# Inverse root mean square moved from GpSimd to VectorE in a two-block transformer kernel

## Chip, cores, metric

The kernel runs on one core of one Trainium2 chip. The metric is the device time of one execution in microseconds, the median of several. One core has TensorE (PE), VectorE (DVE), ScalarE (ACT), GpSimd (POOL) and SyncE (SP), each with an instruction queue of its own that runs in order; they wait for each other by semaphores.

## What is computed

Two blocks over 256 tokens of width 1024, all in fp32. The first block has two layers of an adaptive-norm convolution and pooling mixer; the second has two transformer layers, one with sparse attention ("nsa") and one with differential attention ("diff"), each between two FFNs. What matters here is the norm, which comes ten times, eight of them ahead of a matmul stage and two on a stage's output:

```python
def rms_norm(x, g):
    y = xf * lax.rsqrt(jnp.mean(xf * xf, axis=-1, keepdims=True) + NORM_EPS)
    return (y * g)

# first block, twice
h = rms_norm(x, g_pre[l]) * (1.0 + scale) + shift
...
x = x + gate * rms_norm(y, g_post[l])
# second block, twice
x = x + 0.5 * swiglu(rmsnorm(x, ffn1_norm[layer]), ffn1_w_in[layer], ffn1_w_out[layer])
hn = rmsnorm(x, mix_norm[layer])
...
x = x + y
x = x + 0.5 * swiglu(rmsnorm(x, ffn2_norm[layer]), ffn2_w_in[layer], ffn2_w_out[layer])
```

## The kernel before

Tokens are kept as two tiles `tt` of 128 partitions by 1024 columns: `x` is the residual stream, `xn` the normalised copy. Weights stream from HBM in chunks of 1 MB through three slots `raw`. SyncE issues a load (L369, L398 for x) when VectorE has released the slot (`raw_done`). ScalarE rounds a chunk to a high part `whi` (L565), VectorE takes the difference `wlo` (L841) and releases the slot, and TensorE multiplies with three matmuls per tile (high by high, high by low, low by high: L1369 to L1371, L1385 to L1387, L1402 to L1404). Three slots of `whi` and `wlo` are ahead of TensorE. In the first block there are also chunks of the modulation weights, which VectorE sums by itself (L855, L858, L862).

Between two matmul stages everything is in series, tile by tile. VectorE adds the stage's output to `x` (`residual`, L914, the instruction is L920) and counts up `x_ready`. ScalarE squares a tile with an accumulator, so that `stat` holds the mean square (`sumsq`, L572, L576; in the first layer L633), and counts up `ss_ready`. GpSimd makes the inverse root: one instruction adds the epsilon (`ms`, L455), one raises to the power -0.5 (`rs`, L456), and `rs_ready` counts up (`inverse_rms`, L450). VectorE multiplies `x` by `rs` into `xn` (`normalise`, L893, L897). TensorE transposes `xn` by 8 instructions per tile (`turn`, L1345, L1350). ScalarE and VectorE evict the features to `hT_hi` and `hT_lo` (`to_features`, L580 and L900; L590 and L907; in the first block L587, L1019, L1020), and the first matmul of the next stage waits for the first two of eight.

A layer of the first block ends otherwise: ScalarE squares the stage's output in PSUM (L654), VectorE multiplies it by the gate (L1067), and with GpSimd's root it is added to `x` (L1071). Behind layer 0 three small instructions of the next modulation follow (L983 to L985). VectorE's own function `rsqrt` (L878) makes an inverse root from a bit trick and three Newton steps, in eight dependent instructions for one column; each waits for the one before it. It is used for the norms of heads, once for a single column on 60 partitions (L1268).

GpSimd's queue holds, in order: constants, 20 small loads, `inverse_rms` for layer 0, pooling and convolution, the output's `inverse_rms`, the same for layer 1, the first FFN's roots, the attention masks (L501 to L526) and the roots of the remaining five norms.

The boundaries in the order of the program: start-up into layer 0, layer 0 to layer 1, layer 1 to the first FFN, first FFN to the nsa stage, nsa output to the second FFN, second to third FFN, third FFN to the diff stage, diff output to the fourth FFN. The first of them is called start-up in the text, the other seven boundaries.

Of the kernel before, what the change touches and what calls it, by code (L numbers as in the profile page):

```python
# [10 lines left out]
ACT = mybir.ActivationFunctionType  # L11
AX = mybir.AxisListType

P = 128
T = 256
TT = T // P
D = 1024
KD = D // P
EPS = 1e-6
# [106 lines left out]
def two_blocks_kernel(nc, a, out):  # L126
    ctx = ExitStack()
    with ctx:
        def sb(name, shape, dt=F32):
            return ctx.enter_context(nc.sbuf_tensor(name, shape, dt))  # L130

        def sem(name):
            return ctx.enter_context(nc.semaphore(name))
# [34 lines left out]
        gq = sb("gq", [P, 2])  # L168
        gsub = sb("gsub", [P, 1])
        stat = sb("stat", [P, 64])  # L170
        ms = sb("ms", [P, 4])
        power = sb("power", [P, 1])
        rs = sb("rs", [P, 64])
        nt0 = sb("nt0", [P, 64])
        nt1 = sb("nt1", [P, 64])
# [68 lines left out]
        gate_sb = sem("gate_sb")  # L244
        x_ready = sem("x_ready")
        ss_ready = sem("ss_ready")
        rs_ready = sem("rs_ready")
        xn_ready = sem("xn_ready")
        turned = sem("turned")
        feat_hi = sem("feat_hi")  # L250
# [157 lines left out]
        def _(pool):  # L408
            steps = Tally(pool_step)

            def step(ins):
                pool.wait_ge(pool_step, steps.add(ins))

            step(nc.gpsimd.memset(power[:, :], -0.5))
            step(nc.gpsimd.memset(ident[:, :], 0.0))
            step(nc.gpsimd.affine_select(out=ident[:, :], in_=ident[:, :], compare_op=ALU.not_equal, fill=1.0,
                                         base=0, pattern=[[-1, P]], channel_multiplier=1))
# [29 lines left out]
            assert n_params == N_PARAMS  # L447


            def inverse_rms(n_ss, at=0):  # L450

                for tt in range(TT):
                    pool.wait_ge(ss_ready, n_ss + tt + 1)
                    mean = ms[:, at + tt:at + tt + 1]
                    step(nc.gpsimd.tensor_scalar(mean, stat[:, at + tt:at + tt + 1], EPS, None, ALU.add))  # L455
                    nc.gpsimd.tensor_tensor(rs[:, at + tt:at + tt + 1], mean, power[:, :], ALU.pow)\  # L456
                      .then_inc(rs_ready, 1)

            step(nc.gpsimd.iota(dist[:, :], pattern=[[-1, T]], base=P, channel_multiplier=1,
                                allow_small_or_imprecise_dtypes=True))  # L460
            step(nc.gpsimd.iota(dist_c[:, :, :], pattern=[[P, TT], [-16, NCMP]], base=-31, channel_multiplier=1,
# [1 line left out]
            def pooling(l):  # L463

                p0 = pf[:, 16:20, :]
                src, dst = p0, pool_a
                for g, d in enumerate((1, 2, 4, 8)):
                    step(nc.gpsimd.tensor_copy(dst[:, g:4, 0:d], src[:, g:4, 0:d]))
                    step(nc.gpsimd.tensor_tensor(dst[:, g:4, d:T], src[:, g:4, d:T], src[:, g:4, 0:T - d], ALU.add))
                    src, dst = dst, (pool_b if dst is pool_a else pool_a)  # L470

                for g, w in enumerate(WINDOWS):
                    sv = (pool_a if g % 2 == 0 else pool_b)[:, g, :]
                    step(nc.gpsimd.tensor_tensor(sv[:, 0:16], sv[:, 0:16], count_fix[:, g, :], ALU.mult))
                    step(nc.gpsimd.tensor_scalar(sv, sv, 1.0 / w, None, ALU.mult))
                    step(nc.gpsimd.tensor_tensor(pool_b[:, g, :], sv, p0[:, g, :], ALU.subtract))
                pool.sem_inc(pooled_ready, 1)
# [11 lines left out]


            for l in range(2):
                inverse_rms(4 * l)
                pool.wait_ge(colsd_ready, 2)
                pool.wait_ge(proj_ready, 12 * l + 2)
                pooling(l)
                pool.wait_ge(proj_ready, 12 * l + 6)
                conv(l)
                inverse_rms(4 * l + 2, at=2)
            inverse_rms(8)
            pool.wait_ge(x_ready, 4)  # L500
            for h in range(HQ):  # L501
                slope = 2.0 ** (-0.5 * (h + 1))
# [10 lines left out]
            for f in range(2):  # L513
# [10 lines left out]
            nc.gpsimd.affine_select(out=dist_c[:, :, :], in_=dist_c[:, :, :], compare_op=ALU.is_ge, fill=0.0,  # L524
                                    base=-31, pattern=[[P, TT], [-16, NCMP]],
                                    channel_multiplier=1).then_inc(bias_ready, 1)  # L526
            for n in range(10, 20, 2):
                inverse_rms(n)

# [17 lines left out]
        def _(act):  # L549
            steps = Tally(act_step)  # L550

            def step(ins):
                act.wait_ge(act_step, steps.value(steps.add(ins)))
# [18 lines left out]
            def sumsq(n_x):  # L572

                for tt in range(TT):
                    act.wait_ge(x_ready, 2 * n_x + tt + 1)
                    step(nc.scalar.activation(scratch[:, tt * D:(tt + 1) * D], x[:, tt, :], ACT.Square,  # L576
                                              scale=D ** -0.5, accum_out=stat[:, tt:tt + 1]))
                    act.sem_inc(ss_ready, 1)  # L578

            def to_features(f, dst, scale=None, shift=None):  # L580
# [47 lines left out]
            for l in range(2):  # L628

                if l == 0:  # L630
                    act.wait_ge(x_landed, 16)
                    for tt in range(TT):
                        step(nc.scalar.activation(scratch[:, tt * D:(tt + 1) * D], x[:, tt, :], ACT.Square,  # L633
                                                  scale=D ** -0.5, accum_out=stat[:, tt:tt + 1]))
                        act.sem_inc(ss_ready, 1)
                else:
                    sumsq(0)
                split_to(w_at[("in1", l, IN1_ORDER[0])])
                act.wait_ge(diag_ready, 1 if l == 0 else 4)
                to_features(l, hT_hi, scale=lambda kt: gain1[:, l, kt:kt + 1], shift=lambda kt: shift1[:, l, kt:kt + 1])  # L640
                for n, c in enumerate(IN1_ORDER):
                    w = w_at[("in1", l, c)]
                    split_to(w + LEAD)
                    func = ACT.Silu if c in (6, 7, 10, 11) else ACT.Copy
                    evict(n, w, proj[:, c * 512:(c + 1) * 512], func)
                act.wait_ge(gate_ps, l + 1)
                nc.scalar.activation(gate_row[:, :], acc[:, 4:6, :].rearrange("p b n -> p (b n)"), ACT.Copy)\  # L647
                  .then_inc(gate_sb, 1)
                for c in OUT1_ORDER[:3]:
                    split_to(w_at[("out1", l, c)] + LEAD)  # L650

                for tt in range(TT):
                    bank_complete(act, l, 2 * tt + 1)
                    step(nc.scalar.activation(scratch[:, tt * D:(tt + 1) * D],  # L654
                                              acc[:, 4 + 2 * tt:6 + 2 * tt, :].rearrange("p b n -> p (b n)"),
                                              ACT.Square, scale=D ** -0.5, accum_out=stat[:, 2 + tt:3 + tt]))
                    act.sem_inc(ss_ready, 1)
            ffn_x = {0: 1, 1: 3, 2: 4, 3: 6}
            gain_of = {0: A_F1, 1: A_F2, 2: A_F1 + KD, 3: A_F2 + KD}
# [58 lines left out]
            for n, c in enumerate(NSA_ORDER):  # L718
                w = w_at[("nsa", c)]
                split_to(w + LEAD)  # L720
                if n in (8, 9):

                    tt = n - 8
# [41 lines left out]
            def evict_heads(rnd, b):  # L765
# [14 lines left out]
                                      accum_out=stat[0:HKV * NCMP, 4:5]))  # L780
# [6 lines left out]
            for e in range(2):  # L787
# [3 lines left out]
                                     scale=colB[half, B_NK:B_NK + 1]).then_inc(cmp_sb, 1)  # L791
# [10 lines left out]
            for n in range(12):  # L802
                w = w_at[("diff", n)]
                split_to(min(w + LEAD, w_at[("diff", 11)]))
                if n in (8, 9):

                    tt = n - 8
# [5 lines left out]
            for b in (4, 6, 0, 2):  # L813
# [4 lines left out]
                                     scale=gcol).then_inc(qk_act, 1)  # L818
# [11 lines left out]
        def _(dve):  # L830
# [47 lines left out]
            def rsqrt(dst, src, n, inv_n, parts=P):  # L878


                h, u, v = (t[0:parts, 0:n] for t in (nt0, nt1, nt2))
                step(nc.vector.tensor_scalar(h, src, 0.5 * inv_n, 0.5 * EPS, ALU.mult, ALU.add))
                step(nc.vector.tensor_scalar(v.bitcast(I32), h.bitcast(I32), -0.5, float(SEED), ALU.mult, ALU.add))
                for i in range(3):
                    if n == 1:
                        step(nc.vector.scalar_tensor_tensor(out=u, in0=v, scalar=h, in1=v, op0=ALU.mult, op1=ALU.mult))
                    else:
                        step(nc.vector.tensor_tensor(u, v, v, ALU.mult))
                        step(nc.vector.tensor_tensor(u, u, h, ALU.mult))
                    step(nc.vector.scalar_tensor_tensor(out=dst if i == 2 else v, in0=u, scalar=-1.5, in1=v,  # L890
                                                        op0=ALU.add, op1=ALU.mult))

            def normalise(n_ss, tiles=range(TT)):  # L893

                for tt in tiles:
                    dve.wait_ge(rs_ready, n_ss + tt + 1)
                    nc.vector.tensor_scalar(xn[:, tt, :], x[:, tt, :], rs[:, tt:tt + 1], None, ALU.mult)\  # L897
                      .then_inc(xn_ready, 1)

# [106 lines left out]
            n_ss = 0  # L1006
            n_proj = 0
            for l in range(2):
# [56 lines left out]
                for tt in range(TT):  # L1065
                    dve.wait_ge(ss_ready, n_ss + tt + 1)
                    step(nc.vector.tensor_tensor(  # L1067
                        xn[:, tt, :], acc[:, 4 + 2 * tt:6 + 2 * tt, :].rearrange("p b n -> p (b n)"),
                        gate_row[:, :], ALU.mult))
                    dve.wait_ge(rs_ready, n_ss + tt + 1)  # L1070
                    nc.vector.scalar_tensor_tensor(out=x[:, tt, :], in0=xn[:, tt, :], scalar=rs[:, 2 + tt:3 + tt],  # L1071
                                                   in1=x[:, tt, :], op0=ALU.mult, op1=ALU.add).then_inc(x_ready, 1)
                n_ss += 2
# [126 lines left out]
            for n, c in enumerate(NSA_ORDER):  # L1200
# [23 lines left out]
                if n in (8, 9):  # L1224
                    tt = n - 8
# [73 lines left out]
            for n in range(12):  # L1299
                stream_to(w_at[("diff", min(n + LEAD, 11))])  # L1300
                if n in (8, 9):
                    tt = n - 8
# [463 lines left out]
```

## Time and profile before

| | |
|---|---|
| median of 3 executions | 1429.64 us (1419.90 to 1432.13) |
| the profiled execution | 1429.64 us, its span 1427.8 us |
| busy, of the span | PE 91%, DVE 61%, ACT 40%, POOL 11% |
| DMA | 236.93 MB at 166 GB/s, of which HBM reads 234.92 MB |
| granted TensorE clock, mean of the span | 0.948 |

Times in rows are microseconds from the start of the span. "PE" is a matmul, "PEld" a weight load. In the timeline a row is a start, a length, the engine, line, operation, tiles, and in brackets the idle time of the engine before it and who ended that.

### The profile page before, as it was taken

The numbers are of one execution on the slowest core, as the hardware profiler recorded it, in microseconds if no ns is written. First come the engines' busy times: TensorE is split into PE (matmuls) and PEld (weight loads), VectorE is DVE, ScalarE is ACT, GpSimd is POOL, SyncE is SP. The second block draws the span as 40 slices with busy tenths as digits, with TensorE's granted clock in tenths as the row PEclk, the third lists the DMA queues.
The fourth block names the chain that finished last, engine by engine and source line by source line (L and its number), as shares of the span: only waits on it lengthen the run. The fifth ranks groups of instructions, "written<-read, shape, count | busy, mean of one in ns | idle before, by whom it ended". The sixth has DMA issues, their size and how long they took to land.

```text
span 1427.8 us, 21707 instructions
## 1 busy us (share of the span) xinstructions
PE 1299.8 (91%) x8992; PEld 1214.0 (85%) x8992; DVE 878.0 (61%) x1052; ACT 571.3 (40%) x693; POOL 154.9 (11%) x197
## 2 busy tenths in 40 slices
PE   2697979989999999898899998999998975999998
PEld 2586779879999899786899998999998964899998
DVE  6899887655555557785555555555545477555444
ACT  1333343353333444682433334333334545433331
POOL 4152137078000000000000000000000000000000
PEclk9898989999999998797999999999999987999999
DMA  9795655545555355301455553655554502455551
GB/s 299 227 294 196 216 186 178 198 145 180 177 191 190 119 177 155 118 1 33 158 193 176 180 196 125 207 177 189 192 177 147 180 28 74 135 195 187 177 192 72
DMA packets 187300, 236.93 MB, mean 166 GB/s; under 512 B 5141, under 2 KB 171169, under 8 KB 187233
## 3 DMA queue, kind: packets, MB, share of 16 engines
q1 hardware_dynamic: 186400, 235.09, 50.2%
q8 instruction: 48, 0.79, 0.2%
q0 software_dynamic: 816, 0.89, 0.2%
q14 instruction: 20, 0.16, 0.0%
q10 hardware_dynamic: 16, 0.00, 0.0%
HBM read 234.92 MB, written 1.05 MB: 165 GB/s over the span
## 4 chain that ended last, share of the span: by engine, by line
PE 79%; DVE 14%; ACT 3%; DMA 2%; issue 1%; POOL 1%; POOLq 0%; DVEq 0%; ACTq 0%
PE acc L1369 14%; PE acc L1370 13%; PE acc L1371 13%; PE acc L1402 8%; PE acc L1403 8%; PE acc L1404 8%; PE acc L1385 3%; PE acc L1387 3%; PE acc L1386 3%; DVE wlo L841 2%; DVE ada L858 2%; DVE region L858 2%; PE acc L1576 1%; DMA raw<-in_w_in_dram 1%; DMA raw<-in_w_ada_dram 1%
## 5 line engine op out<-in xcount | busy, mean ns | idle before, releaser
L841 DVE TENSOR_TENSOR wlo<-raw,whi 128x2048 fp32r<-128x2048 f32 x199 | 455.9, 2296 | 383.6 <-ACT whi L565 382.0
L1369 PE MATMUL acc<-hT_hi,whi 128*128 128x256 f32 x1792 | 517.1, 289 | 34.7 <-DVE wlo L841 25.3
L565 ACT ACTIVATE whi<-raw 128x2048 fp32r<-128x2048 f32 x199 | 379.0, 1909 | 413.8 <-PE acc L1404 150.2
L1370 PE MATMUL acc<-hT_lo,whi 128*128 128x256 f32 x1792 | 513.4, 287 | 0.0
L1371 PE MATMUL acc<-hT_hi,wlo 128*128 128x256 f32 x1792 | 513.2, 286 | 0.0
L1369 PEld LDWEIGHTS acc<-hT_hi,whi 128*128 128x128 f32 x1792 | 350.5, 196 | 40.1 <-DVE wlo L841 27.1
L1370 PEld LDWEIGHTS acc<-hT_lo,whi 128*128 128x128 f32 x1792 | 350.8, 196 | 1.9 <-issue 0.5
L1371 PEld LDWEIGHTS acc<-hT_hi,wlo 128*128 128x128 f32 x1792 | 350.4, 196 | 0.0
L1402 PE MATMUL acc<-whi,sT_hi 128*128 128x512 f32 x480 | 188.3, 392 | 4.3 <-ACT bias L647 3.2
L1403 PE MATMUL acc<-wlo,sT_hi 128*128 128x512 f32 x480 | 187.7, 391 | 0.0
L1404 PE MATMUL acc<-whi,sT_lo 128*128 128x512 f32 x480 | 187.3, 390 | 0.0
L455 POOL TENSOR_SCALAR ms<-stat 128x1 f32<-128x1 f32 x20 | 7.2, 360 | 973.5 <-ACTq L578 866.4
L1402 PEld LDWEIGHTS acc<-whi,sT_hi 128*128 128x128 f32 x480 | 90.7, 189 | 23.0 <-ACT bias L647 3.6
L1385 PE MATMUL acc<-whi,hT_hi 128*128 128x256 f32 (+1 forms) x368 | 106.6, 290 | 3.2 <-DVE hT_lo L907 1.9
L1404 PEld LDWEIGHTS acc<-whi,sT_lo 128*128 128x128 f32 x480 | 90.4, 188 | 19.2
L1387 PE MATMUL acc<-whi,hT_lo 128*128 128x256 f32 (+1 forms) x368 | 106.1, 288 | 0.0
L1386 PE MATMUL acc<-wlo,hT_hi 128*128 128x256 f32 (+1 forms) x368 | 106.1, 288 | 0.0
L1403 PEld LDWEIGHTS acc<-wlo,sT_hi 128*128 128x128 f32 x480 | 90.7, 189 | 17.2
L600 ACT ACTIVATE region<-acc 128x512 f32<-128x512 f32 x44 | 26.3, 597 | 161.1 <-PE acc L1371 161.0
L1385 PEld LDWEIGHTS acc<-whi,hT_hi 128*128 128x128 f32 x368 | 73.2, 199 | 3.9 <-issue 2.5
L1386 PEld LDWEIGHTS acc<-wlo,hT_hi 128*128 128x128 f32 x368 | 73.2, 199 | 0.0
L1387 PEld LDWEIGHTS acc<-whi,hT_lo 128*128 128x128 f32 x368 | 73.2, 199 | 0.0
(229 smaller groups left out, 1144.0 us busy)
## 6 DMA issues: line engine op xcount, KB each, us to landing
raw<-in_ffn_w_in_dram SPq DMA_DIRECT2D x88, 1024.0 KB, 5.1
raw<-in_ffn_w_out_dram SPq DMA_DIRECT2D x44, 1024.0 KB, 4.9
raw<-in_w_ada_dram SPq DMA_DIRECT2D x24, 1024.0 KB, 5.6
raw<-in_w_in_dram SPq DMA_DIRECT2D x24, 1024.0 KB, 5.2
raw<-in_diff_w_in_dram SPq DMA_DIRECT2D x12, 1024.0 KB, 5.1
raw<-in_nsa_w_in_dram SPq DMA_DIRECT2D x10, 1024.0 KB, 5.2
raw<-in_w_out_dram SPq DMA_DIRECT2D x8, 1024.0 KB, 5.3
raw<-in_nsa_cmp_w_dram SPq DMA_DIRECT2D x4, 1024.0 KB, 6.4
```

What stands on the lines that cost most here:

```text
L565: nc.scalar.activation(whi[:, w % SPL, 0:n], raw[:, r % RAW, 0:n], ACT.Copy).then_inc(hi_ready, 1)
L841: nc.vector.tensor_tensor(wlo[:, w % SPL, 0:n], raw[:, r % RAW, 0:n], whi_f[:, w % SPL, 0:n], ALU.subtract).then_inc(raw_done, 1)
L858: ins = nc.vector.scalar_tensor_tensor(out=to, in0=v[:, k, :], scalar=cact[:, k:k + 1], in1=to, op0=ALU.mult, op1=ALU.add)
L1369: nc.tensor.matmul(o, hi[:, kt, cs], hT_hi[:, kt, :], start=kt == 0, stop=False)
L1370: nc.tensor.matmul(o, hi[:, kt, cs], hT_lo[:, kt, :], start=False, stop=False)
L1371: ins = nc.tensor.matmul(o, lo[:, kt, cs], hT_hi[:, kt, :], start=False, stop=kt == KD - 1)
L1385: nc.tensor.matmul(o, hT_hi[:, kt, ts], hi[:, kt, :], start=kt == 0, stop=False)
L1386: nc.tensor.matmul(o, hT_hi[:, kt, ts], lo[:, kt, :], start=False, stop=False)
L1387: ins = nc.tensor.matmul(o, hT_lo[:, kt, ts], hi[:, kt, :], start=False, stop=kt == KD - 1)
L1402: nc.tensor.matmul(o, sh, hi[:, k, ns], start=start and k == 0, stop=False)
L1403: nc.tensor.matmul(o, sh, lo[:, k, ns], start=False, stop=False)
L1404: ins = nc.tensor.matmul(o, sl, hi[:, k, ns], start=False, stop=stop and k == 1)
```

## The change

GpSimd's `inverse_rms` goes, with its tiles `ms` and `power` and the semaphore `rs_ready`. VectorE waits for `ss_ready` itself and runs `rsqrt` on the one column of `stat`, directly ahead of the instruction that reads the root. The division by 1024 moves from the scale of ScalarE's square into the first instruction of `rsqrt`.

```diff
@@ gpsimd
-            step(nc.gpsimd.memset(power[:, :], -0.5))
...
-            def inverse_rms(n_ss, at=0):
-
-                for tt in range(TT):
-                    pool.wait_ge(ss_ready, n_ss + tt + 1)
-                    mean = ms[:, at + tt:at + tt + 1]
-                    step(nc.gpsimd.tensor_scalar(mean, stat[:, at + tt:at + tt + 1], EPS, None, ALU.add))
-                    nc.gpsimd.tensor_tensor(rs[:, at + tt:at + tt + 1], mean, power[:, :], ALU.pow)\
-                      .then_inc(rs_ready, 1)
...
             for l in range(2):
-                inverse_rms(4 * l)
                 pool.wait_ge(colsd_ready, 2)
                 pool.wait_ge(proj_ready, 12 * l + 2)
                 pooling(l)
                 pool.wait_ge(proj_ready, 12 * l + 6)
                 conv(l)
-                inverse_rms(4 * l + 2, at=2)
-            inverse_rms(8)
             pool.wait_ge(x_ready, 4)
...
-            for n in range(10, 20, 2):
-                inverse_rms(n)
@@ scalar, sumsq (and the same at L633 and L654)
                     step(nc.scalar.activation(scratch[:, tt * D:(tt + 1) * D], x[:, tt, :], ACT.Square,
-                                              scale=D ** -0.5, accum_out=stat[:, tt:tt + 1]))
+                                              accum_out=stat[:, tt:tt + 1]))
@@ vector, normalise
                 for tt in tiles:
-                    dve.wait_ge(rs_ready, n_ss + tt + 1)
+                    dve.wait_ge(ss_ready, n_ss + tt + 1)
+                    rsqrt(rs[:, tt:tt + 1], stat[:, tt:tt + 1], 1, 1.0 / D)
                     nc.vector.tensor_scalar(xn[:, tt, :], x[:, tt, :], rs[:, tt:tt + 1], None, ALU.mult)\
                       .then_inc(xn_ready, 1)
@@ vector, end of a layer of the first block
                         gate_row[:, :], ALU.mult))
-                    dve.wait_ge(rs_ready, n_ss + tt + 1)
+                    rsqrt(rs[:, 2 + tt:3 + tt], stat[:, 2 + tt:3 + tt], 1, 1.0 / D)
                     nc.vector.scalar_tensor_tensor(out=x[:, tt, :], in0=xn[:, tt, :], scalar=rs[:, 2 + tt:3 + tt],
                                                    in1=x[:, tt, :], op0=ALU.mult, op1=ALU.add).then_inc(x_ready, 1)
```

The lines of the changed kernel lie 17 or 18 lower in VectorE's part. On VectorE at the last boundary, ahead of the fourth FFN, the order before is the four residual instructions, the two of `xn` and the features:

```order
L920 SCALAR_TENSOR_TENSOR x<-acc,x 128x512 x4
L897 TENSOR_SCALAR xn<-x,rs 128x1024 x2
L907 SCALAR_TENSOR_TENSOR hT_lo<-acc,colA,hT_hi 128x256 x8
```

Of the changed kernel, VectorE at the same place, up to the `xn` of the first tile (`nt` are the three work columns of `rsqrt`; the same nine rows follow for the second tile):

```order
L903 SCALAR_TENSOR_TENSOR x<-acc,x 128x512 x4
L864 TENSOR_SCALAR nt<-stat 128x1
L865 TENSOR_SCALAR nt<-nt 128x1
L868 SCALAR_TENSOR_TENSOR nt<-nt 128x1
L872 SCALAR_TENSOR_TENSOR nt<-nt 128x1
L868 SCALAR_TENSOR_TENSOR nt<-nt 128x1
L872 SCALAR_TENSOR_TENSOR nt<-nt 128x1
L868 SCALAR_TENSOR_TENSOR nt<-nt 128x1
L872 SCALAR_TENSOR_TENSOR rs<-nt 128x1
L880 TENSOR_SCALAR xn<-x,rs 128x1024
```

Eight instructions stand ahead of each `xn`, behind all four of the residual. On VectorE at the end of layer 0, the order before:

```order
L1067 TENSOR_TENSOR xn<-acc,bias 128x1024
L1071 SCALAR_TENSOR_TENSOR x<-xn,rs,x 128x1024
L1067 TENSOR_TENSOR xn<-acc,bias 128x1024
L1071 SCALAR_TENSOR_TENSOR x<-xn,rs,x 128x1024
L983 TENSOR_TENSOR mod<-acc,colB 128x16
```

Of the changed kernel, VectorE from the root of the second tile's output on:

```order
L1050 TENSOR_TENSOR xn<-acc,bias 128x1024
L864 TENSOR_SCALAR nt<-stat 128x1
L865 TENSOR_SCALAR nt<-nt 128x1
L868 SCALAR_TENSOR_TENSOR nt<-nt 128x1
L872 SCALAR_TENSOR_TENSOR nt<-nt 128x1
L868 SCALAR_TENSOR_TENSOR nt<-nt 128x1
L872 SCALAR_TENSOR_TENSOR nt<-nt 128x1
L868 SCALAR_TENSOR_TENSOR nt<-nt 128x1
L872 SCALAR_TENSOR_TENSOR rs<-nt 128x1
L1054 SCALAR_TENSOR_TENSOR x<-xn,rs,x 128x1024
L966 TENSOR_TENSOR mod<-acc,colB 128x16
```

Here the eight stand between the gate product and the write of `x`, for both tiles, and two more groups of eight follow behind the modulation.

## Rows read from the trace of the kernel before

**Rows 1.** The page, shares of the chain that ended last.

```profile
PE 79%; DVE 14%; ACT 3%; DMA 2%; issue 1%; POOL 1%; POOLq 0%; DVEq 0%; ACTq 0%
```

**Rows 2.** Waits: who for whom, us in total, times, the longest.

```profile
DVE xn L897 <- POOL rs L456: 11.1, 10, 1.5
```

**Rows 3.** Timeline of the boundary ahead of the fourth FFN.

```profile
1228.94 0.69 DVE L920 SCALAR_TENSOR_TENSOR x<-acc,x 128x512 f32<-128x512 f32 x1 [0.74 <-PE acc L1404]
...
1229.67 0.75 DVE L897 TENSOR_SCALAR xn<-x,rs 128x1024 f32<-128x1024 f32 x1
...
1230.63 0.18 ACT L576 ACTIVATION_READ_ACCUMULATOR scratch<-x 128x1 f32 x1
...
1231.25 0.56 POOL L456 TENSOR_TENSOR rs<-ms,power 128x1 f32<-128x1 f32 x1
1231.84 0.75 DVE L897 TENSOR_SCALAR xn<-x,rs 128x1024 f32<-128x1024 f32 x1 [1.42 <-POOL rs L456]
...
1232.65 0.48 PE L1350 MATMUL acc<-ident,xn 128*128 128x128 f32 x1 [1.07 <-DVE xn L897]
```

**Rows 4.** Timeline of VectorE, the one-column rsqrt of the nsa stage.

```profile
582.54 0.15 DVE L882 TENSOR_SCALAR nt<-stat 60x1 f32<-60x1 f32 x1
...
582.90 0.21 DVE L886 SCALAR_TENSOR_TENSOR nt<-nt 60x1 f32<-60x1 f32 x1
...
584.20 0.47 DVE L1270 TENSOR_SCALAR cmp_small<-acc,rs 60x64 f32<-60x64 f32 x2
```

**Rows 5.** Timeline of VectorE in start-up.

```profile
21.29 0.35 DVE L855 TENSOR_SCALAR region<-raw,cact 128x256 f32<-128x256 f32 x1 [2.52 <-DMA raw<-in_w_ada_dram]
...
24.77 0.75 DVE L897 TENSOR_SCALAR xn<-x,rs 128x1024 f32<-128x1024 f32 x1
25.44 0.35 DVE L855 TENSOR_SCALAR region<-raw,cact 128x256 f32<-128x256 f32 x1
...
29.65 0.06 DVE L977 MEMSET region<- 128x1 f32 x1 [0.17 <-DVE colB L975]
```

**Rows 6.** Timeline of the boundary from layer 1 to the first FFN.

```profile
290.85 1.28 DVE L1071 SCALAR_TENSOR_TENSOR x<-xn,rs,x 128x1024 f32<-128x1024 f32 x1
...
292.24 1.22 DVE L1067 TENSOR_TENSOR xn<-acc,bias 128x1024 f32<-128x1024 f32 x1
...
293.50 1.29 DVE L1071 SCALAR_TENSOR_TENSOR x<-xn,rs,x 128x1024 f32<-128x1024 f32 x1
...
296.43 3.67 PE L1350 MATMUL acc<-ident,xn 128*128 128x128 f32 x16 [5.42 <-DVE xn L897]
...
297.11 0.75 DVE L897 TENSOR_SCALAR xn<-x,rs 128x1024 f32<-128x1024 f32 x1 [0.74 <-POOL rs L456]
```

**Rows 7.** Timeline of the boundary from layer 0 to layer 1.

```profile
173.01 1.28 DVE L1071 SCALAR_TENSOR_TENSOR x<-xn,rs,x 128x1024 f32<-128x1024 f32 x1
...
174.74 0.17 DVE L985 SCALAR_TENSOR_TENSOR gain<-mod,colA 128x8 f32<-128x8 f32 x1
...
176.57 0.75 DVE L897 TENSOR_SCALAR xn<-x,rs 128x1024 f32<-128x1024 f32 x1 [0.74 <-POOL rs L456]
```

**Rows 8.** Windows of 6 us behind each restart: PE busy, PEclk, DMA share, GB/s.

```profile
180.50:186.50 6.00, 5.96 (x35) 0.68 0.01 1
300.70:306.70 6.00, 5.95 (x48) 1.00 0.00 0
494.30:500.30 6.00, 5.98 (x35) 0.66 0.00 0
694.40:700.40 6.00, 5.83 (x47) 1.00 0.00 0
887.80:893.80 6.00, 5.92 (x38) 0.74 0.00 0
1082.30:1088.30 6.00, 5.90 (x38) 0.73 0.00 0
1235.20:1241.20 6.00, 5.93 (x35) 0.68 0.00 0
```

More of the change, by code:

```diff
@@ L170, in two_blocks_kernel @@
         stat = sb("stat", [P, 64])
-        ms = sb("ms", [P, 4])
-        power = sb("power", [P, 1])
         rs = sb("rs", [P, 64])
@@ L246, in two_blocks_kernel @@
         ss_ready = sem("ss_ready")
-        rs_ready = sem("rs_ready")
         xn_ready = sem("xn_ready")
@@ L633, in _ @@
                         step(nc.scalar.activation(scratch[:, tt * D:(tt + 1) * D], x[:, tt, :], ACT.Square,
-                                                  scale=D ** -0.5, accum_out=stat[:, tt:tt + 1]))
+                                                  accum_out=stat[:, tt:tt + 1]))
                         act.sem_inc(ss_ready, 1)
@@ L655, in _ @@
                                               acc[:, 4 + 2 * tt:6 + 2 * tt, :].rearrange("p b n -> p (b n)"),
-                                              ACT.Square, scale=D ** -0.5, accum_out=stat[:, 2 + tt:3 + tt]))
+                                              ACT.Square, accum_out=stat[:, 2 + tt:3 + tt]))
                     act.sem_inc(ss_ready, 1)
```

## The prediction

> **What bounds the kernel now.** I read the page's chain of work first. TensorE holds 79% of it and VectorE 14% [rows 1], so a microsecond counts only where TensorE stands still or VectorE is itself on the chain. Next the table of waits, for the handoff that the change takes away: the line that makes the normalised tile xn (L897) waited for GpSimd's inverse root 10 times, 11.1 us in all and at most 1.5 us [rows 2]. It looks like a saving of 11 us. Then the timeline at one stage boundary, because there everything between the old residual and the next matmul is in series [rows 3]. The reader should see three things in it. The second residual tile x ends at about 1229.65 (1228.94 plus 0.69, with a little to the next start). VectorE then starts xn of tile 0 at 1229.67 with no wait: GpSimd had made its root beside VectorE's residual. Only xn of tile 1 waits, at 1231.84, behind ScalarE's sum of squares (its read-out starts at 1230.63) and GpSimd's two small instructions. TensorE's transposes of tile 1 start at 1232.65, at the end of that xn, and the next matmuls follow them. So the start of xn of tile 1 sets the restart of TensorE. There are seven such boundaries, and a start-up.
>
> **What one chain costs.** The change puts eight dependent one-column VectorE instructions where GpSimd's two stood. The same eight, on 60 partitions, are in this trace: first start 582.54, the reader of the result starts at 584.20, so C = 1.66 us [rows 4]. The plain ones take 0.15, those with a tensor scalar operand 0.21, and some 0.04 lies between. The changed kernel has 128 partitions, which I take to work side by side, so I take 1.66. Bounds: the shortest VectorE instruction that I have is a one-column memset of 0.06 us [rows 5], eight of which are 0.48; the longest instruction of the chain, 0.21 plus 0.04, eight times, gives 2.0.
>
> The Trainium skill (VectorE: DVE Perf Modes, the section on the TRN2 errata) has a table by which an SBUF instruction costs 58 cycles plus its elements, an estimate of 61 ns here and 0.49 us for the chain; the same section's measured fp32 formula, 151 cycles plus elements, gives 158 ns and an estimate of 1.27 us. The rows of this trace bear out the second for the plain instructions and neither for the whole chain; by the first the sum further down would be about 2 us faster, by the second 13 us slower.
>
> **Five boundaries of the common kind** (three behind an FFN, two behind an attention's output; the last is the one shown). Before, xn of tile 0 starts at 1229.67 and of tile 1 at 1231.84, 2.17 later [rows 3]. After: VectorE is free at 1229.67 and starts root 0; xn 0 starts at 1229.67 + C = 1231.33; the next VectorE instruction can start 0.67 behind it (24.77 to 25.44 [rows 5]), by which time tile 1's sum is long there (1230.81); root 1 takes another C, so xn 1 starts at 1233.66. That is 1.82 later than before (2C - 1.50), because two chains in series on VectorE replace work that lay on GpSimd beside VectorE and ScalarE. TensorE is waiting and nothing absorbs it. Five times 1.82 is 9.1 us.
>
> **The boundary from layer 1 to the first FFN** has two roots more, between the gate product (L1067) and the write of x (L1071) of each tile. Before: L1071 starts at 290.85, L1067 of tile 1 at 292.24, its L1071 at 293.50, xn 1 at 297.11 [rows 6]. After: 290.85 + 1.66 = 292.51 for the first L1071, + 1.29 (its own length) = 293.80 for L1067, + 1.26 (292.24 to 293.50) = 295.06, + 1.66 = 296.72 for the second L1071, + 1.29 = 298.01 (298.05 with the handoff), + 1.66 = 299.71 for xn 0, + 0.67 + 1.66 = 302.04 for xn 1. That is 4.93 late. TensorE's transposes of tile 0 ran until 298.27 (half of 3.67 from 296.43), which is 0.35 behind the end of xn 1, and that slack is lost, so I count 4.6.
>
> **The boundary from layer 0 to layer 1** is alike up to the second x: 173.01 becomes 176.23 (3.22 late) and ends at 177.51. The modulation's three small instructions, which before covered part of the wait for GpSimd (the last at 174.74), now add their 0.6 (the first follows the second x at 174.33, the last ends at 174.91): root 0 starts at 178.15, xn 0 at 179.81, xn 1 at 182.14, against 176.57 [rows 7]. That is 5.6 late, 5.2 after the same slack.
>
> **Start-up.** Root 0 of layer 0 costs nothing: behind xn 0 VectorE sits idle for a weight chunk until 21.29, for 2.52 us, more than a whole chain. Root 1 is inserted ahead of xn at 24.77, in a row of chunk sums with no idle time behind it, on the chain: 1.66 us [rows 5].
>
> **Costs at nothing.** ScalarE's squares lose a scale that is an immediate of the same instruction. GpSimd's 41 instructions go; after its other work there is nothing that waits for it before the attention masks, and these are built beside the first FFN either way. The factor 1/D moves into the first instruction of the chain. No DMA moves. SyncE's loads wait for a slot that VectorE's split frees; at the restart the DMA share is 0.00 or 0.01 in all seven windows [rows 8], so the buffers are full, and a longer gap can't be used to load ahead.
>
> The sum is 1.66 + 5.2 + 4.6 + 9.1 = 20.6 us. As a function of the chain it has C once at start-up, 2C at each of five boundaries and 4C at each of two: 19C - 10.9.
>
> **TensorE's clock.** In the 6 us behind each restart the granted clock averages 0.68, 1.00, 0.66, 1.00, 0.74, 0.73 and 0.68 [rows 8]. A mean of 0.68 is 3.84 us at the half level (1.2 GHz, the rest at 2.4), and costs TensorE half of that. The seven together lose (3.84 + 4.08 + 3.12 + 3.24 + 3.84)/2 = 9.1 us. The two at 1.00 lose nothing today, and the longer, more broken gap ahead of them (tile 0's transposes, a pause, tile 1's) can bring both down: two more such stretches of about 3.6 us cost 3.6 us. Bounds -9.1 (all seven at full clock) and +3.6; I take the half of the latter, 1.8.
>
> The Trainium skill (TensorE: Matmul & The Clock Gate, Why this matters for your kernels) tells to keep the gaps between bursts of matmuls short, since the clock falls in a long one; by that both full-clock boundaries fall and the term is the whole 3.6. The trace agrees in five of seven.
>
> The profiled execution took 1429.64 us for a span of 1427.8 and is the median of the runs shown, so the forecast is 1429.64 + 20.6 + 1.8 = 1452.0 us.
>
> **Rivals.**
> A, the short chain. If small dependent instructions ran on 128 partitions as fast as the memset (C = 0.48), 19C - 10.9 is no longer exact, since ScalarE's sum arrives later than the chain ends; the same rows give +0.5 at start-up, -0.45 at each common boundary (xn 1 then follows tile 1's sum at once, at about 1231.4), and +1.1 and +0.5 at the two others, -0.2 in all: 1429.4, not slower. It decides from C = 1.33 downwards, where the sum falls below 1%. For it: 0.06 us in one row. Against: 1.66 measured in the same code.
> B, the stream swallows part. In the two layers the weight stream may be the bound rather than TensorE; then start-up and the first boundary (6.9 us) vanish in waits for chunks: 1445.1. For it: VectorE waited 2.52 us for a chunk. Against: each load is released by VectorE, so it is late too, and no DMA runs at the restart.
> C, the clock takes more: with all seven at the half level for the whole 6 us, 21 us are lost instead of 9.1, 11.9 more instead of 1.8: 1462.1.
> D, the clock gives back: all seven at full clock, 1441.1, still slower but within 1%.
> E, the waits' sum is right: the 11.1 us go and the chain hides under ScalarE's squares: 1418.5. Rows 3 speak against it, since VectorE has nothing else to do there.
>
> **How the numbers follow.** Forecast 0.76, A 0.03, B 0.06, C 0.07, D 0.07, E 0.01. The range 1441 to 1462 takes in B, C and D and the chain's upper bound of 2.0 (19 x 2.0 - 10.9 = 27.1, 1458.5); the earlier runs' own spread, 1419.9 to 1432.1, is why I don't narrow it. A measurement of this kernel can tell about 1% (14.3 us) from no change. Slower by over 1%: the forecast, C and B, 0.89. Within 1%: D and A, 0.10. Faster by over 1%: 0.01, for what is left of E.
>
> **What would show it.** Right: in the trace of after, eight one-column instructions ahead of each xn, 1.66 us from first to reader; at the common boundaries xn 1 starts 4.0 us after the last x instead of 2.2; the idle time of the transposes grows; GpSimd is silent after the masks. The step from chain to total is wrong if the restarts are late by the amounts above and the span isn't. The whole is wrong if the chain takes under 1.33 us.

## The result and the profile after

The changed kernel took 1447.62 us (median of 4, 1447.05 to 1449.43), the kernel before 1426.27 us (median of 4, 1419.90 to 1432.13): a ratio of 1.0154, with an interval of 1.0111 to 1.0197, so 22 us slower (16 to 28). Four further executions of the changed kernel took 1445.89, 1443.23, 1447.70 and 1456.37 us. The forecast was 1452.0 us, 1441 to 1462. The span of the profiled execution is 1444.6 us against 1427.8.

The chain of work on the page of the changed kernel, shares of the span, to be held against [rows 1]:

```profile
PE 76%; DVE 17%; DMA 3%; ACT 2%; issue 1%; DVEq 0%; ACTq 0%
```

GpSimd's 1% is gone and VectorE has three points more. The 10 waits of VectorE for GpSimd ahead of xn [rows 2] are gone; what waits for xn now is TensorE (who for whom, us in total, times, the longest):

```profile
PE acc L1333 <- DVE xn L880: 37.7, 14, 9.9
```

Before, the same row read 20.9 us at 12 times. The last boundary in the changed kernel's timeline, which answers to [rows 3]:

```profile
1244.69 1.06 ACT L558 ACTIVATE scratch<-x 128x1024 f32<-128x1024 f32 x1 [1.56 <-DVE x L903]
1244.69 0.15 DVE L864 TENSOR_SCALAR nt<-stat 128x1 f32<-128x1 f32 x1
1244.87 0.15 DVE L865 TENSOR_SCALAR nt<-nt 128x1 int32<-128x1 int32 x1
1245.06 0.22 DVE L868 SCALAR_TENSOR_TENSOR nt<-nt 128x1 f32<-128x1 f32 x1
1245.32 0.16 DVE L872 SCALAR_TENSOR_TENSOR nt<-nt 128x1 f32<-128x1 f32 x1
...
1245.65 0.19 ACT L558 ACTIVATION_READ_ACCUMULATOR scratch<-x 128x1 f32 x1
...
1246.41 0.75 DVE L880 TENSOR_SCALAR xn<-x,rs 128x1024 f32<-128x1024 f32 x1
1247.08 0.15 DVE L864 TENSOR_SCALAR nt<-stat 128x1 f32<-128x1 f32 x1
...
1248.79 0.75 DVE L880 TENSOR_SCALAR xn<-x,rs 128x1024 f32<-128x1024 f32 x1
...
1252.22 0.55 PE L1352 MATMUL acc<-hT_hi,whi 128*128 128x256 f32 x1 [0.65 <-DVE hT_lo L890]
```

The reader should see VectorE at work without a wait from 1244.69 to 1249.54. The first chain takes 1.72 us to its xn, the second begins 0.67 behind the start of that xn and takes 1.71. The sum of tile 1 is there at 1245.84, well before VectorE asks for it at 1247.08. From the end of the last x (1244.65) to the first matmul it is now 7.57 us; before it was 5.64 (1229.63 to 1235.27).

Where the time went, from the timelines. A gap is the time from the end of the last x to the first matmul; a stage runs from that matmul to the end of its last x. Two pairs of profiles are needed, as the section on the hardware tells: the kernel before was profiled three times and the changed one twice. The 3.1 us behind the last x are the same everywhere and are in the span alone.

| us | before_3 | after_2 | more | before_2 | first profile after | more |
|---|---|---|---|---|---|---|
| start to the first matmul on hT | 45.50 | 47.31 | 1.8 | 45.53 | 47.20 | 1.7 |
| layers 0 and 1 | 242.79 | 250.28 | 7.5 | 243.20 | 249.27 | 6.1 |
| seven gaps | 39.65 | 54.54 | 14.9 | 39.81 | 54.53 | 14.7 |
| four FFNs | 754.53 | 756.11 | 1.6 | 754.40 | 758.65 | 4.2 |
| nsa stage | 194.79 | 195.02 | 0.2 | 180.46 | 183.74 | 3.3 |
| diff stage | 147.23 | 147.81 | 0.6 | 147.19 | 148.12 | 0.9 |
| span | 1427.6 | 1454.1 | 26.6 | 1413.7 | 1444.6 | 30.9 |

The clock behind the seven restarts in the first profile after, in windows of 6 us as in [rows 8] (length, PE busy, granted clock, DMA share, GB/s):

```profile
187.50:193.50 6.00, 5.83 (x35) 0.73 0.00 0
313.10:319.10 6.00, 5.96 (x36) 0.68 0.00 0
510.20:516.20 6.00, 6.00 (x33) 0.60 0.00 0
701.50:707.50 6.00, 6.00 (x33) 0.62 0.00 0
898.90:904.90 6.00, 6.00 (x31) 0.57 0.00 0
1096.50:1102.50 6.00, 5.97 (x30) 0.54 0.00 0
1252.20:1258.20 6.00, 5.98 (x37) 0.71 0.00 0
```

Both boundaries that had full clock before are down (the second and the fourth, 0.68 and 0.62). Of the five others the three in the middle are lower than before (0.60, 0.57 and 0.54 against 0.66, 0.74 and 0.73), the first and the last a little higher (0.73 and 0.71 against 0.68). No DMA runs here, as before.

### The profile page after: what moved, and what is told of

The parts are those of the page before. It is cut to its first block, busy times and chain, and to the rows that moved or that the text cites. A ratio compares the mean times of both kernels' runs of the same rounds, so it can differ in the third digit from the quotient of the medians.

```text
span 1444.6 us, 21821 instructions
## 1 busy us (share of the span) xinstructions
PE 1303.2 (90%) x8992; PEld 1215.2 (84%) x8992; DVE 906.5 (63%) x1212; ACT 571.0 (40%) x693; POOL 129.9 (9%) x156
## 4 chain that ended last, share of the span: by engine, by line
PE 76%; DVE 17%; DMA 3%; ACT 2%; issue 1%; DVEq 0%; ACTq 0%
PE acc L1352 13%; PE acc L1353 13%; PE acc L1354 13%; PE acc L1385 8%; PE acc L1386 8%; PE acc L1387 7%; PE acc L1368 3%; PE acc L1370 3%; PE acc L1369 3%; DVE wlo L823 2%; DVE ada L840 2%; DMA raw<-in_w_in_dram 2%; DVE region L840 1%; DMA raw<-in_w_ada_dram 1%; DVE nt L868 1%
## 5 line engine op out<-in xcount | busy, mean ns | idle before, releaser
L1386 PEld LDWEIGHTS acc<-wlo,sT_hi 128*128 128x128 f32 x480 | 91.3, 190 | 17.5
L582 ACT ACTIVATE region<-acc 128x512 f32<-128x512 f32 x44 | 26.4, 599 | 165.3 <-PE acc L1354 165.3
L1333 PE MATMUL acc<-ident,xn 128*128 128x128 f32 x160 | 37.7, 417 | 50.1 <-DVE xn L880 37.7
L1333 PEld LDWEIGHTS acc<-ident,xn 128*128 128x128 f32 x160 | 30.9, 219 | 56.8 <-DVE xn L880 43.0
```

What stands on the lines that cost most here:

```text
L1333: ins = nc.tensor.transpose(acc[:, kt // 2, (kt % 2) * T + tt * P:(kt % 2) * T + tt * P + P], xn[:, tt, kt * P:(kt + 1) * P], ident[:, :])
L1386: nc.tensor.matmul(o, sh, lo[:, k, ns], start=False, stop=False)
```

## The experiments

A chain is C long. In each run's verdict the ratio to the kernel before stands first; microseconds are the ratio's, times the median of before on that chip. The ratio is an estimate from all executions and not the quotient of the two medians; where the two are far apart, both are given.

**Only the five common boundaries on VectorE** (five_only):

```diff
                 for tt in tiles:
-                    dve.wait_ge(rs_ready, n_ss + tt + 1)
+                    if n_ss >= 10:
+                        dve.wait_ge(ss_ready, n_ss + tt + 1)
+                        rsqrt(rs[:, tt:tt + 1], stat[:, tt:tt + 1], 1, 1.0)
+                    else:
+                        dve.wait_ge(rs_ready, n_ss + tt + 1)
...
-            for n in range(10, 20, 2):
-                inverse_rms(n)
```

> Only the five common boundaries (nsa stage and everything behind it) have their two roots on VectorE; start-up, the first block and the first FFN keep GpSimd's. Theory 1 (two chains in series between the last residual and the restart of TensorE; a chain is 1.71 us in the trace of the changed kernel): each of the five restarts is 2 x 1.71 - 1.50 = 1.92 us later, 9.6 us together, plus 0 to 3 us of TensorE's clock, so 9.6 to 12.6 us slower than before; the time from the end of the last x to the first matmul is 7.6 us at these five and 6.2 and 6.0 at the two of the first block, as before. Rival (the whole loss comes from the first block, where VectorE is busiest): within 3 us of before.

Measured: 1.0061 (1.0034 to 1.0089), 8.7 us slower (4.8 to 12.7). All five gaps are 7.57 us and the two of the first block 6.25 and 5.97, as before. The total lies just under the 9.6 to 12.6 expected, the interval takes in both. The rival falls.

**Only start-up, the first block and the first FFN on VectorE** (first_only), the counterpart: `if n_ss < 10` takes the root on VectorE, the two output roots too, and GpSimd keeps the loop over the last five.

> The counterpart: start-up, both layers of the first block and the first FFN's norm on VectorE, the five common boundaries on GpSimd. Theory 1: 1.7 at start-up, 5.5 and 4.9 at the two boundaries, with the clock about 12 to 14 us slower than before; with the run of the five alone the two parts add up to the whole change, 21 us, within 5 us. Rival (the weight stream swallows the delays of the first block): under 6 us slower.

Measured: 1.0093 (1.0062 to 1.0123), 13.2 us slower (8.8 to 17.5). By the ratios the parts add up to 21.9 us against 22.0 of the whole, but such closeness is luck: the medians of this run are 21.3 us apart and those of five_only 7.8, which adds up to 29.1. That the parts add up is shown better by the profiles, at the end of this section. The weight stream swallowed nothing: start-up is 1.7 us later here too (the first matmul at 47.46 against 45.76).

**The same work off the path** (off_path): the kernel before with twenty more chains on VectorE, whose result is not read.

```diff
                 stream_to(w_at[("diff", min(n + LEAD, 11))])
+                if n < 8 or n == 11:
+                    rsqrt(spare[:, 0:1], spare[:, 1:2], 1, 1.0)
```

and likewise seven in the nsa projections and one at each FFN's end.

> The kernel before, with twenty additional one-column chains on VectorE whose result nobody reads, put behind chunk differences in the nsa and diff projections and at the ends of the FFNs, where VectorE idles. Theory 1 (only the place between the last x and the restart counts): no change, within 5 us. Rival (VectorE's total time counts, whatever its place): 20 x 1.71 = 34 us of work, of which at least half, 17 us, shows.

Measured: 1.0007 (0.9977 to 1.0037), no change to within 5 us. The groups by line show VectorE with as many one-column instructions as in the changed kernel (busy us, mean ns, idle time before):

```profile
L887 DVE SCALAR_TENSOR_TENSOR nt<-nt 128x1 f32<-128x1 f32 (+1 forms) x63 | 13.8, 219 | 2.3
```

and in the changed kernel:

```profile
L868 DVE SCALAR_TENSOR_TENSOR nt<-nt 128x1 f32<-128x1 f32 (+1 forms) x63 | 13.9, 220 | 2.2
```

The same 63 instructions, with their chains, cost nothing that can be told from noise at one place and 22 us at the other.

**A longer chain** (six_steps): `newton=6` in the twenty one-column roots of the changed kernel. Each step flips the sign, so these roots are negative.

> The changed kernel with six Newton steps in its twenty one-column roots instead of three: a chain of 3.06 us (0.45 more per step) instead of 1.71. Theory 1: by 19C - 10.9 it is 19 x 3.06 - 10.9 = 47 us slower than before, with 0 to 6 us of clock, so 47 to 53 us; the common boundary takes 2 x 1.35 = 2.7 us more from x to the first matmul than in the changed kernel, 10.3 us. Rival (the handoff and not the chain's length costs): as the changed kernel, 21 us slower.

Measured: 1.0320 (1.0290 to 1.0350), 45.6 us slower (41.3 to 49.8), where 19C - 10.9 says 47 and the expectation, with the clock, 47 to 53; the medians are 49.9 us apart. The common gap is 10.26 us, 2.69 above the changed kernel's. In the timeline at the last boundary:

```profile
1270.14 0.69 DVE L903 SCALAR_TENSOR_TENSOR x<-acc,x 128x512 f32<-128x512 f32 x1 [0.74 <-PE acc L1387]
...
1273.94 0.75 DVE L880 TENSOR_SCALAR xn<-x,rs 128x1024 f32<-128x1024 f32 x1
...
1277.67 0.75 DVE L880 TENSOR_SCALAR xn<-x,rs 128x1024 f32<-128x1024 f32 x1
...
1281.10 0.55 PE L1352 MATMUL acc<-hT_hi,whi 128*128 128x256 f32 x1 [0.66 <-DVE hT_lo L890]
```

Between the two xn lie 3.73 us, 0.67 plus a chain of 3.06.

**A shorter chain** (one_step): `newton=1` at the same places.

> The changed kernel with one Newton step instead of three in its twenty one-column roots (the roots are then good to about three digits only): a chain of 0.81 us instead of 1.71. Theory 1: 19 x 0.81 - 10.9 = 4.5 us slower than before, 0 to 8 with the clock; the common boundary takes 5.8 us from the last x to the first matmul. Rival (a fixed cost of having the root on VectorE, such as its semaphore waits): 10 us or more.

Measured: 1.0031 (0.9992 to 1.0071), 4.4 us slower (-1.1 to 10.1), against 4.5 by the formula; the medians are equal. The total hardly tells the two theories apart, the gaps do: 5.78, 5.53, 6.00, 5.77 and 5.78 us at the five common boundaries, where 5.8 was expected. No fixed cost beside the chain's length is to be seen.

**Tile 1 alone on VectorE** (split_tiles): in five_only, `if n_ss >= 10 and tt == 1`, and GpSimd makes tile 0's root.

> As the run of the five boundaries alone, but only the root of tile 1 is on VectorE; tile 0's stays on GpSimd, where it is hidden. Theory 1 (of the loss, most comes from tile 0's chain, which was hidden before, and the smaller part from the chain being longer than GpSimd's two instructions): xn of tile 1 starts one chain, 1.71 us, after its sum instead of 1.0, so each of the five restarts is about 0.7 us later, 3.7 us in all, against 9.6 with both. Rival (both chains cost alike): half of the 9.6, 4.8, at a boundary 0.96.

Measured: 1.0022 (0.9983 to 1.0061), 3.1 us slower (-2.4 to 8.7). The gaps tell more than the total: 6.41 us at all five, 0.77 above the 5.64 of [rows 3] and 1.03 above the 5.38 of the three boundaries where TensorE still had full clock. The timeline at the boundary ahead of the diff stage:

```profile
1084.76 0.75 DVE L901 TENSOR_SCALAR xn<-x,rs 128x1024 f32<-128x1024 f32 x1
...
1085.72 0.18 ACT L576 ACTIVATION_READ_ACCUMULATOR scratch<-x 128x1 f32 x1
1085.98 0.15 DVE L882 TENSOR_SCALAR nt<-stat 128x1 f32<-128x1 f32 x1 [0.47 <-ACTq L578]
...
1087.70 0.75 DVE L901 TENSOR_SCALAR xn<-x,rs 128x1024 f32<-128x1024 f32 x1
```

VectorE idles 0.47 us for the sum and then takes the chain, 2.94 us from xn to xn where GpSimd's way took 2.17. So 0.77 of the 1.93 us comes from the chain being longer than GpSimd's two instructions, and 1.16 from tile 0's chain standing ahead, which GpSimd had hidden. The rival's even halves would have been 0.96; the gap rules that out, the total could not.

**The delay made by GpSimd** (gpsimd_delay): in the kernel before, ahead of the power of tile 1 at the five common boundaries,

```diff
+                    for _ in range(6 if n_ss >= 10 and tt == 1 else 0):
+                        step(nc.gpsimd.tensor_scalar(mean, mean, 0.0, None, ALU.add))
```

> The kernel before with six idle additions of zero in series on GpSimd ahead of the power of tile 1, at the five common boundaries only: about 0.31 us each, 1.9 us in all, so the same lateness as the two chains on VectorE give. Theory 1 (TensorE's standing still is the whole cost, whichever engine makes it): the restarts are 7.5 us behind the last x, the total 9 to 13 us above before, as in the run of the five alone. Rival (part of the loss is VectorE's own, later in the stage): the restarts late as said, the total clearly less, under 6 us.

Measured: 1.0029 (1.0003 to 1.0055), 4.1 us slower (0.4 to 7.9), below the 9 to 13 expected and inside the rival's range. The delay itself was as meant: gaps of 7.13 to 7.40 us. Ahead of the diff stage:

```profile
1077.97 0.75 DVE L899 TENSOR_SCALAR xn<-x,rs 128x1024 f32<-128x1024 f32 x1
...
1081.89 0.75 DVE L899 TENSOR_SCALAR xn<-x,rs 128x1024 f32<-128x1024 f32 x1 [3.17 <-POOL rs L458]
```

The absolute medians of the two kernels with late restarts are alike, 1430.39 us here and 1431.71 us in five_only, on two different chips. The kernel before had a median of 1429.24 us beside this run and of 1423.89 us beside the other. The ratio moved with the reference, whose executions lie in two groups (see the hardware section), so the total does not decide between the theories.

The profile does. The rival says that TensorE's late restart costs little when VectorE is left alone. But no stage behind such a restart made up for it: from the first matmul to the last x the second to fourth FFN and the diff stage took 190.01, 190.26, 189.43 and 148.45 us here, against 187.92, 189.14, 189.47 and 147.23 in the kernel before. With the nsa stage left out, the span is 16.8 us longer than before, of which 3.2 us lie ahead of the first delayed restart, where the kernel is unchanged, so that the edit did not make them. In five_only it is 13.4 us, of which 1.0 lies there. So GpSimd's delay costs 13.6 us and VectorE's chains 12.4: theory 1 holds and the rival falls, as far as one profile shows, and that of the slowest execution of the run (1435.51 us).

**The masks later** (masks_late): `pool.wait_ge(xn_ready, 6)` in place of `pool.wait_ge(x_ready, 4)` in the changed kernel.

> The changed kernel, with GpSimd's attention masks started behind the first FFN's xn instead of behind x. In the trace of the changed kernel the two chains of that boundary take 2.00 and 1.87 us while GpSimd's first masks run beside them, against 1.72 elsewhere. Theory (contention of the two engines): both chains are back at 1.72, that restart 0.4 us earlier; the total can't tell it. Rival (chance): the chains stay at 1.9 to 2.0.

Measured: 1.0138 (1.0077 to 1.0198), as the changed kernel. The first FFN's gap fell from 8.02 to 7.57 us. First the changed kernel's timeline there, then this run's:

```profile
305.15 0.15 DVE L864 TENSOR_SCALAR nt<-stat 128x1 f32<-128x1 f32 x1
305.21 0.85 POOL L487 TENSOR_SCALAR bias<-dist 128x256 f32<-128x256 f32 x1 [54.70 <-DVE x L1054]
...
306.24 0.38 DVE L872 SCALAR_TENSOR_TENSOR nt<-nt 128x1 f32<-128x1 f32 x1
...
307.15 0.78 DVE L880 TENSOR_SCALAR xn<-x,rs 128x1024 f32<-128x1024 f32 x1
```

```profile
305.35 0.15 DVE L864 TENSOR_SCALAR nt<-stat 128x1 f32<-128x1 f32 x1
...
307.07 0.75 DVE L880 TENSOR_SCALAR xn<-x,rs 128x1024 f32<-128x1024 f32 x1
```

The chain of tile 0 is 2.00 us beside the masks and 1.72 without, that of tile 1 1.89 and 1.71: work on GpSimd beside VectorE makes the chain longer, 0.45 us in all, once.

**More profiles of both kernels**, unchanged (before_2, before_3, after_2):

> The kernel before once more, unchanged, for a second profile. Its executions lie near 1420 or near 1430 us. Theory (the two lie apart by the nsa stage, whose TensorE clock falls or holds during the attention): from the first matmul of that stage to its last x the profile shows about 195 us where the total is near 1430, and about 183 to 187 where it is near 1420; the seven restarts are as in the first profile, 39.6 us of gaps in all. Rival (it is spread over all stages): the nsa stage is within 2 us of 195 in both.

> A third profile of the unchanged kernel, for the same question: an nsa stage of about 183 to 187 us with a total near 1420, or of 195 us with one near 1430.

> The changed kernel once more, for a second profile. Theory: seven gaps of 54 us in all, an nsa stage of 183 to 184 us as in its first profile, and a total of 1445 to 1448; so the changed kernel stays with the shorter nsa stage, while the kernel before has it in about half of its executions. Rival (chance): an nsa stage of 195 us and a total near 1457.

Measured: 1415.57 us with an nsa stage of 180.46, below the 183 to 187 expected; 1429.37 us with 194.79; and for the changed kernel 1456.03 us with 195.02. The theory on where the two groups lie holds. What was said of the changed kernel is wrong: it has the long nsa stage too. Its gaps were 54.5 us again.

**All profiles without the nsa stage.** Since that stage moves by itself, the rest of the span shows the cost of each edit better than the total. The three profiles of the kernel before have 1232.9, 1233.2 and 1232.8 us of it, the two of the changed kernel 1260.9 and 1259.1.

| run | nsa stage, us | rest of the span, us | rest above before | by the ratio |
|---|---|---|---|---|
| off_path | 195.0 | 1234.7 | 1.7 | 1.0 |
| one_step | 187.1 | 1239.9 | 6.9 | 4.4 |
| split_tiles | 194.6 | 1242.7 | 9.7 | 3.1 |
| five_only | 183.1 | 1246.4 | 13.4 | 8.7 |
| first_only | 187.0 | 1247.4 | 14.4 | 13.2 |
| gpsimd_delay | 183.9 | 1249.8 | 16.8 | 4.1 |
| changed, second and first profile | 195.0, 183.7 | 1259.1, 1260.9 | 26.1, 27.9 | 22.0 |
| masks_late | 183.1 | 1262.5 | 29.5 | 19.7 |
| six_steps | 186.8 | 1287.8 | 54.8 | 45.6 |

The two parts, 13.4 and 14.4, add up to 27.8 us, against 26.1 and 27.9 for the whole. Each row is one profile, and some 2 us between two of them mean nothing. The totals by the ratio are smaller. The likely reason, an estimate from the totals, is that the kernel before had the long nsa stage in about half of its executions (25 of the 53 on the two chips took 1429 us or more) and most of these runs had it more rarely.

## Why the prediction came out

**The chain.** Forecast C = 1.66 us from sixty partitions, measured 1.71 to 1.72 on 128. The Trainium skill (VectorE: DVE Perf Modes, the section on the TRN2 errata) has 58 cycles plus elements, an estimate of 0.49 us for eight; the measured chain is 3.5 times that. The formula that the same section gives for an fp32 tensor_tensor add, 151 cycles plus elements, makes an estimate of 158 ns; that fits the plain instructions of the chain (0.15 to 0.16), not those with a tensor scalar operand (0.22).

**The place.** Two chains in series between x and xn: forecast 1.82 us per common boundary, measured 1.93 where TensorE's transposes of tile 1 ran at the lower clock before as well as after (2C - 1.50 with the measured C is 1.92). Where they ran at full clock before (three of five, a gap of 5.38 us), the loss is 2.19: they now take 1.97 us instead of 1.09, and from xn of tile 1 to the first matmul it is 3.43 us instead of 3.18. The gaps grew by 14.7 to 14.9 us, the four output roots and their surroundings by 6 to 7.5, start-up by 1.7 to 1.8; the three together were forecast at 20.6 and measured at 22.5 to 24.2. Of the difference 0.45 is the masks', and about 0.8 the transposes' at three boundaries.

**The formula.** 19C - 10.9 says 4.5, 21.6 and 47.2 us for chains of 0.81, 1.71 and 3.06; measured by the ratios 4.4, 22.0 and 45.6, and in the profiles without the nsa stage 6.9, 26.1 to 27.9 and 54.8. The time grows with the chain as the formula says; what the profiles have on top is 2 to 8 us. TensorE's clock, which the formula leaves out, is the largest part of it that the windows show.

**Costs at nothing.** ScalarE and the stream cost nothing that is to be seen: start-up and the first boundary are late by what the chains give, and the two parts add up. GpSimd's part was not quite nothing: that the masks would run beside the chains was in the trace to be foreseen and was not.

**The clock** is the term that was mis-sized. Forecast 1.8 us with an upper bound of 3.6, under the assumption that only the two boundaries with full clock could change. In the first profile after, the seven windows lose 15.3 us against 9.1 before, 6.2 more, above the bound; in the second the two of the first block are at full clock and the five others sum to 10.3, 1.2 more. The term moves with the execution in the kernel before too: in before_2 the windows lose 6.7. At the five common restarts the mean clock, 0.66 to 0.74 at four and full at one before [rows 8], is 0.54 to 0.73 at all five in both profiles. The Trainium skill (TensorE: Matmul & The Clock Gate, Why this matters for your kernels) tells to avoid long idle gaps between bursts of matmuls, since the clock falls in them, so longer gaps should cost clock; these traces agree in the sum and not at each boundary, as two gaps of 8.64 and 8.01 us in the second profile were followed by full clock.

**What was not in the prediction.** The nsa stage moves by 11 to 14 us from one execution to the next. The paired profiles put the changed kernel 26.6 and 30.9 us behind; outside the nsa stage that is 26.4 and 27.6, where 20.6 + 1.8 = 22.4 was forecast. Between medians it is 21 us. The reference is a mixture of both groups; the four timed executions of the changed kernel, 1447.05 to 1449.43 us, lie beside the profile with 183.7 us and far from the 1456.03 us of the profile with 195.02, so they most likely all had the shorter stage. So the mechanism came out and the closeness of the number is partly luck: the forecast started from 1429.64 us and the median of before became 1426.27, 3.4 us of the 4.4 by which the total missed, and the difference, 22.4 forecast and 21 to 22 measured, came out because a mostly shorter nsa stage offset 4 to 5 us of chains and clock that the sum did not have.

Rival A is ruled out by the measured C, B by start-up and the first boundary, which are late by the whole of their chains, and E by a slower kernel. Neither C nor D came true as stated, with all seven restarts at one level: the windows lost 15.3 and 10.3 us, between 0 and 21.

No run beats the kernel before. The nearest of those that move work off GpSimd are split_tiles and one_step, 3.1 and 4.4 us behind by the ratio, both within the noise: the first shows in its gaps that even tile 1 alone is 0.77 us or more better left to GpSimd, and the second has less exact roots.

## What to carry to other kernels

An engine handoff that shows in the table of waits (here 11.1 us) is no saving until what takes its place is cheaper on the path: count what the slow engine hid for the tiles that did not wait. At a barrier where everything is in series, a chain of tiny dependent instructions costs its full length for every tile, here 0.15 to 0.25 us for each instruction, while the same work where VectorE idled cost nothing to be seen. And where a kernel's executions fall into two groups, compare profiles of the same group before reading a difference of medians.

## What the runs showed of the hardware

The kernel before takes either 1415 to 1426 or 1429 to 1432 us. The difference lies in the nsa stage, in TensorE's clock during the attention. The stage has more than two lengths: in the 13 profiles it took 180.5 us once, 183.1 to 183.9 four times, 186.8 to 187.1 three times and 194.6 to 195.0 five times. The windows of the nsa stage (length, then the busy time and count of PE, PEld, DVE, ACT, POOL, then the granted clock, DMA share, GB/s), first of before_3, then of before_2:

```profile
494.10:688.90 194.80, 182.67 (x1261) 166.38 (x1261) 134.85 (x226) 102.06 (x223) 0.79 (x2) 0.88 0.30 99
```

```profile
494.60:675.10 180.50, 166.74 (x1261) 151.29 (x1261) 134.58 (x226) 101.95 (x222) 0.79 (x2) 0.97 0.32 107
```

The counts and the busy times of VectorE and ScalarE are alike; TensorE's clock is 0.88 and 0.97 of full, and the same 1261 matmuls keep it busy for 15.9 us more. Within the stage the clocks part during the attention, first the kernel before in its first profile, then before_2:

```profile
560.00:600.00 40.00, 35.89 (x238) 33.02 (x239) 32.84 (x46) 26.47 (x59) 0.00 (x0) 0.76 0.42 140
600.00:640.00 40.00, 39.99 (x322) 35.78 (x321) 32.70 (x75) 28.64 (x101) 0.00 (x0) 0.90 0.00 1
```

```profile
560.00:600.00 40.00, 34.19 (x279) 30.55 (x278) 35.73 (x52) 28.22 (x65) 0.00 (x0) 0.96 0.40 140
600.00:640.00 40.00, 39.41 (x342) 35.54 (x340) 36.98 (x99) 30.55 (x105) 0.00 (x0) 1.00 0.01 1
```

The changed kernel has both kinds as well, first its second profile, then its first:

```profile
509.80:704.80 195.00, 182.49 (x1261) 166.44 (x1261) 134.85 (x226) 102.04 (x221) 0.00 (x0) 0.87 0.30 99
```

```profile
510.20:693.90 183.70, 172.44 (x1261) 156.78 (x1261) 134.76 (x226) 101.80 (x222) 0.00 (x0) 0.93 0.32 105
```

What decides between them stays open. That all 22 executions of five_only and gpsimd_delay took 1429 us or more, while the kernel before went down to 1415 in the same comparisons, shows that they are slower than its lower group. An estimate from the profiles says more: with the 1246.4 and 1249.8 us outside the nsa stage and a long stage of 195 us these executions would have taken over 1440 us, and none did (the highest took 1439.01). It was not tried what moves a kernel from one length of the stage to another.

The one-column VectorE instruction at L872 took 0.38 us at 306.24 in the first profile after, while GpSimd worked on the first attention mask, and 0.16 with the masks later.
